# Late recurrence steps of a hybrid mixer: ScalarE scales the numerators into a scratch tile, VectorE adds all heads in one operation a step later

### What does this kernel compute?

```python
def step(carry, inp):                      # once per chunk and direction
    ...
    num = inter[..., None] * jnp.einsum('bhvd,bhtd->bhtv', c_prev, qc) + jnp.einsum('bhts,bhsv->bhtv', s, vc)
    den = inter * jnp.einsum('bhd,bhtd->bht', n_prev, qc) + jnp.sum(s, axis=-1)
    h_out = num / jnp.maximum(jnp.abs(den), jnp.exp(-m_t))[..., None]
    ...
    c_new = decay[..., None, None] * c_prev + jnp.einsum('bhsv,bhsd->bhvd', vc, wk)
...
h_f, st_f = mlstm_scan(q, k, v, log_i[0], log_f[0], st_f)
h_b, st_b = mlstm_scan(flip(q), flip(k), flip(v), flip(log_i[1]), flip(log_f[1]), st_b)
h = head_norm(h_f + jnp.flip(h_b, 2), norm_g).astype(p.dtype)
y_m = o * h
y = jnp.concatenate([y_g, y_m], axis=-1) @ w_out
```

### What does the change do?

In the late steps (s from 8 on), DVE makes the reciprocals only. ACT then multiplies the four heads of the numerators by them, out of PSUM into a scratch tile `htmp` with two places, and DVE adds all four heads of it to `hs` in one operation, one iteration later. The numerators of even late steps lie in banks 0 and 1, of odd ones in 4 and 5, and `back(s)` waits for the scaling of step s - 2 in place of the division of step s - 1. `htmp` lies where the first values of the context were. GpSimd's loads for the next stage wait for the last sum. The first 8 steps keep their form.

```diff
--- before.py
+++ after.py
@@ -233,6 +233,7 @@
         wk = region(WK, YG)
         et = wk("et", [P, 2, H, P])
         qs = wk("qs", [P, 2, H, P])
+        htmp = at(VTR, "htmp", [P, 2, H, P])
         vw = wk("vw", [P, 2, H, V1])
 
 
@@ -353,6 +354,8 @@
         h_done = sem("h_done")
         su_done = sem("su_done")
         state_up = sem("state_up")
+        rden_ready = sem("rden_ready")
+        h_scaled = sem("h_scaled")
         hstat_ready = sem("hstat_ready")
         hroot_ready = sem("hroot_ready")
         hscale_ready = sem("hscale_ready")
@@ -486,9 +489,13 @@
             a = 3 * R64 + n * ROWS + 32 * d
             return cols[:, a:a + H]
 
-        def num_view(b):
-
-            return ps[:, 4 + b, 0:2 * V1].rearrange("p (a v) -> p a v", v=V1)
+        def nbank(s):
+
+            return 0 if s >= NT and s % 2 == 0 else 4
+
+        def num_view(b, s=0):
+
+            return ps[:, nbank(s) + b, 0:2 * V1].rearrange("p (a v) -> p a v", v=V1)
 
         XS_TURNS = [len(range(i, NTC + NT, 4)) for i in range(4)]
 
@@ -572,6 +579,7 @@
             pool.wait_ge(su_done, NSU)
             pool.wait_ge(f_done, NS)
             pool.wait_ge(qs_done, NS)
+            pool.wait_ge(h_done, NS)
             pool.dma_start(wr[:], w_router[0].rearrange("(k p) n -> p k n", p=P)).then_inc(op_in, 16)
             for dst, src, s in ((grow, modrows[:, 0:D], op_in), (b2row, modrows[:, D:2 * D], op_in),
                                 (a2row, modrows[:, 2 * D:3 * D], op_in), (ffng, norm_ffn_g, op_in),
@@ -935,11 +943,20 @@
                                        ACT.Copy).then_inc(sk_c, 1)
                 if 1 <= s <= NS:
                     act.wait_ge(num_done, s)
-                    if s >= 3:
+                    if 3 <= s <= NT + 2:
                         act.wait_ge(h_done, s - 2)
+                    nb = nbank(s - 1)
                     act.activation(den[:, (s - 1) % 2, 0, :].rearrange("p (a b) -> p a b", a=2),
-                                   ps[:, 4:6, 0:2 * V1].rearrange("p a (b v) -> p a b v", v=V1)[:, :, :, P],
+                                   ps[:, nb:nb + 2, 0:2 * V1].rearrange("p a (b v) -> p a b v", v=V1)[:, :, :, P],
                                    ACT.Abs).then_inc(abs_done, 1)
+                if s > NT:
+                    if s > NT + 2:
+                        act.wait_ge(h_done, s - 2)
+                    act.wait_ge(rden_ready, s - NT)
+                    for h in range(H):
+                        last = act.activation(htmp[:, s % 2, h], num_view(h // 2, s - 1)[:, h % 2, 0:P], ACT.Copy,
+                                              scale=den[:, (s - 1) % 2, 2, h:h + 1])
+                    last.then_inc(h_scaled, 1)
                 if 1 <= s <= H:
                     act.activation(ygTh[:, s - 1], ygT[:, s - 1], ACT.Copy).then_inc(yg_hi, 1)
                 if s == NS - 1:
@@ -1293,10 +1310,16 @@
                 pe.wait_ge(qs_done, s + 1)
                 if s >= 2:
                     pe.wait_ge(state_up, s - 1)
-                if s >= 1:
+                if 1 <= s < NT:
                     pe.wait_ge(h_done, s)
+                if s == NT:
+                    pe.wait_ge(sk_c, 2 * NT)
+                if s == NT + 1:
+                    pe.wait_ge(h_done, NT)
+                if s >= NT + 2:
+                    pe.wait_ge(h_scaled, s - NT - 1)
                 for h in range(H):
-                    o = ps[:, 4 + h // 2, h % 2 * V1:(h % 2 + 1) * V1]
+                    o = num_view(h // 2, s)[:, h % 2, :]
                     mm(o, et[:, s % 2, h], vt[:, NTC + c0, h], True, False)
                     last = mm(o, qs[:, s % 2, h], state[:, d, h], False, True)
                 last.then_inc(num_done, 1)
@@ -1374,9 +1397,10 @@
             pe.wait_ge(state_up, NSU)
             pe.wait_ge(st_done, NS)
             pe.wait_ge(qs_done, NS)
+            pe.wait_ge(h_scaled, NT - 1)
             out_first(0, range(H))
-            pe.wait_ge(h_done, NS)
             out_first(1, range(2))
+            pe.wait_ge(h_scaled, NT)
             head_turn(0)
             head_turn(1)
             out_first(1, range(2, H))
@@ -1810,19 +1834,14 @@
                 dve.wait_ge(abs_done, s + 1)
                 dn = den[:, s % 2]
                 link(dve.tensor_tensor(dn[:, 1, :], dn[:, 0, :], col("E", d, c0), ALU.max))
-                link(dve.reciprocal(dn[:, 2, :], dn[:, 1, :]))
                 if j < NT // 2:
+                    link(dve.reciprocal(dn[:, 2, :], dn[:, 1, :]))
                     for b in range(2):
                         last = dve.tensor_tensor(hs[:, c0, 2 * b:2 * b + 2], num_view(b)[:, :, 0:P],
                                                  dn[:, 2, 2 * b:2 * b + 2].unsqueeze(2).to_broadcast([P, 2, P]), ALU.mult)
                     last.then_inc(h_done, 1)
                 else:
-                    for h in range(H):
-                        last = dve.scalar_tensor_tensor(out=hs[:, c0, h], in0=num_view(h // 2)[:, h % 2, 0:P],
-                                                        scalar=dn[:, 2, h:h + 1], in1=hs[:, c0, h],
-                                                        op0=ALU.mult, op1=ALU.add)
-                    link(last)
-                    dve.nop().then_inc(h_done, 1)
+                    dve.reciprocal(dn[:, 2, :], dn[:, 1, :]).then_inc(rden_ready, 1)
                 if s < NSU:
                     dve.wait_ge(su_done, s + 1)
                     a = 32 * d + c0
@@ -1832,6 +1851,12 @@
                                                         scalar=decb[:, a + 8 * h:a + 8 * h + 1], in1=upd,
                                                         op0=ALU.mult, op1=ALU.add)
                     last.then_inc(state_up, 1)
+            def add_head(s):
+
+                c1 = chunk(s)
+                dve.wait_ge(h_scaled, s - NT + 1)
+                dve.tensor_tensor(hs[:, c1], hs[:, c1], htmp[:, (s + 1) % 2], ALU.add).then_inc(h_done, 1)
+
             def head_stats(n):
 
                 c1 = ORDER[n]
@@ -1888,12 +1913,16 @@
                     if s >= 3:
                         dve.wait_ge(state_up, min(s - 2, NSU))
                     close_step(s - 1)
+                if s >= NT + 2:
+                    add_head(s - 2)
                 if 2 <= s <= H + 1:
                     k = s - 2
                     dve.wait_ge(yg_hi, k + 1)
                     dve.tensor_tensor(ygTl[:, k], ygT[:, k], ygTh[:, k].bitcast(F32), ALU.subtract).then_inc(yg_lo, 1)
                 if s >= NS - 1:
                     out_low(s - NS + 1)
+            add_head(NS - 1)
+            dve.wait_ge(h_done, NS)
             head_stats(0)
             out_low(2)
             for n in range(1, 4):
```

### What does the profiler show before the change?

The page is one execution under the profiler, slowest core; times in us unless marked ns, Lnnn a source line. Parts: engine busy times, 40 slices in busy tenths (PEclk is TensorE's granted clock), DMA queues, the critical chain, the costliest instruction groups (busy, mean ns, idle before and its releaser), DMA issues.

```text
span 1794.9 us, 21845 instructions
## 1 busy us (share of the span) xinstructions
PE 1671.7 (93%) x8224; PEld 1368.6 (76%) x8224; DVE 1348.8 (75%) x1305; ACT 1043.0 (58%) x960; POOL 146.4 (8%) x137
## 2 busy tenths in 40 slices
PE   5989999999889609999999999999999999999995
PEld 2579997888767508888888888888888888888884
DVE  2556543417854488889888898888898898899897
ACT  5253122236432307777777777777777777777775
POOL 3001100002100000101101101001011011011010
PEclk9899999999989859999999999999999999999998
DMA  9115631021222628999999999999999999999996
GB/s 340 55 33 158 194 106 48 24 70 48 85 82 100 251 83 325 359 390 383 369 398 372 372 395 371 380 390 369 381 390 368 384 387 369 388 387 366 389 378 243
DMA packets 204424, 492.81 MB, mean 275 GB/s; under 512 B 5700, under 2 KB 18792, under 8 KB 204376
## 3 DMA queue, kind: packets, MB, share of 16 engines
q1 hardware_dynamic: 188128, 436.35, 65.4%
q0 software_dynamic: 13248, 47.09, 8.7%
q10 hardware_dynamic: 3000, 8.70, 1.2%
HBM read 471.07 MB, written 21.05 MB: 274 GB/s over the span
## 4 chain that ended last, share of the span: by engine, by line
PE 87%; DVE 8%; ACT 2%; issue 1%; DMA 1%; ACTq 0%; DVEq 0%; POOL 0%; POOLq 0%
PE ps L1073 83%; PE ps L1479 2%; PE ps L1442 1%; DVE topi L1966 1%; DVE topv L1965 1%; DVE affT L1968 1%; DVE hs L1821 1%; DVE ring L2049 1%; PE ps L1091 0%; PE ps L1398 0%; ACT h2T L969 0%; DVE wl L2016 0%; ACT hs L909 0%; DVE bns L1839 0%; DVE wol L1873 0%
## 5 line engine op out<-in xcount | busy, mean ns | idle before, releaser
L2016 DVE TENSOR_TENSOR wl<-ring,wh 128x2048 fp32r<-128x2048 f32 x384 | 877.8, 2290 | 111.0 <-ACT wh L1017 110.8
L1017 ACT ACTIVATE wh<-ring 128x2048 fp32r<-128x2048 f32 x384 | 736.9, 1920 | 286.5 <-PE ps L1073 286.5
L1073 PE MATMUL ps<-wh,xel 128*128 128x512 f32 x1024 | 408.1, 398 | 1.4 <-DVE xel L1996 1.4
L1073 PE MATMUL ps<-wh,xeh 128*128 128x512 f32 x1024 | 401.6, 392 | 0.0
L1073 PE MATMUL ps<-wl,xeh 128*128 128x512 f32 x1024 | 400.9, 392 | 0.0
L1073 PEld LDWEIGHTS ps<-wh,xeh 128*128 128x128 f32 x1024 | 192.5, 188 | 45.0
L1073 PEld LDWEIGHTS ps<-wh,xel 128*128 128x128 f32 x1024 | 192.6, 188 | 42.7 <-DVE xel L1996 1.8
L1073 PEld LDWEIGHTS ps<-wl,xeh 128*128 128x128 f32 x1024 | 192.7, 188 | 41.1
L1073 PE MATMUL ps<-wh,hidl 128*128 128x512 f32 x512 | 204.0, 398 | 0.0
L1073 PE MATMUL ps<-wh,hidh 128*128 128x512 f32 x512 | 200.8, 392 | 0.0
L1073 PE MATMUL ps<-wl,hidh 128*128 128x512 f32 x512 | 200.3, 391 | 0.0
(11 more groups left out here) (367 smaller groups left out, 1997.6 us busy)
## 6 DMA issues: line engine op xcount, KB each, us to landing
ring<-in_w_gate_e SPq DMA_DIRECT2D x64, 2048.0 KB, 8.6
ring<-in_w_up_e SPq DMA_DIRECT2D x64, 2048.0 KB, 8.2
ring<-in_w_down_e SPq DMA_DIRECT2D x64, 2048.0 KB, 10.0
mbw<-in_w_mod POOLq DMA_DIRECT2D x32, 512.0 KB, 5.1
hpr<-in_w_in SPq DMA_DIRECT2D x12, 1024.0 KB, 5.4
moda<-in_w_mod SPq DMA_DIRECT2D x4, 2048.0 KB, 19.6
xs<-in_x POOLq DMA_DIRECT2D x8, 512.0 KB, 7.0
wor<-in_w_out SPq DMA_DIRECT2D x2, 2048.0 KB, 8.1
```

The lines of the kernel that those rows point to most:

```text
L1017: act.activation(whv[m % 4], eview(m), ACT.Copy).then_inc(hi_done, 1)
L1073: return pe.matmul(o, l, r, start=start, stop=stop)
L2016: dve.tensor_tensor(wlv[m % 4], eview(m), whv[m % 4].bitcast(F32), ALU.subtract).then_inc(lo_done, 1)
```

### How long did it take before?

| what | value |
|---|---|
| three runs | 1795.26, 1795.7 and 1799.47 us, median 1795.7 us |
| the profiled execution | 1796.74 us, its span 1794.9 us, mean granted PE clock 0.972 |
| busy over the span | PE 1671.7 us (93%), DVE 1348.8 us (75%), ACT 1043.0 us (58%), POOL 146.4 us (8%) |
| chain that ended last | PE 87%, DVE 8%, ACT 2% |
| stretch 449 to 478 us (late steps), 29 us | PE 23.88 us, DVE 25.42 us, ACT 10.17 us, POOL 8.28 us busy, clock 1.00 |
| stretch 478 to 508 us (statistics, first output products), 30 us | PE 29.10 us, DVE 25.46 us, ACT 17.34 us busy, clock 1.00 |

### What happened to the run time?

The kernel needs nearly the same time, 0.37% less.

In runs on one chip, the changed kernel took 1791.31 us (median of 9, 1787.88 to 1793.78) against 1797.09 us (median of 9, 1794.27 to 1800.08) for the kernel before. The medians are 5.78 us apart, 0.32%. The ratio estimated from all runs is 0.9963, with a 95% interval of 0.9952 to 0.9974: faster by 0.37%, between 4.7 and 8.6 us. The profiled execution took 1793.0 us, its span is 1791.2 us and its mean granted clock 0.970.

The account below looks back on a forecast made before the run. The prediction took VectorE to bound the late steps, with TensorE's work and a new two-engine loop at 3.6 us next. About 2.3 us from late steps and 1 us at the scan's end gave 1795.7 - 3.3 = 1792.4 us, range 1790.2 to 1795.0.

Parts of the forecast that it names:

- VectorE sets the pace, its step of 4.08 us is filled: Late steps: VectorE's division and sum, state update, qs, et and denominators were said to fill the whole 4.08 us step.
- TensorE's own work is 3.6 us: Late steps: TensorE's work, 4.08 less 0.48 us of waiting, was said to keep VectorE's full relief from arriving.
- A loop of exponentials, products, denominators and scaling of 3.6 us: Late steps after the change: new loop between ScalarE and VectorE, 1.14 + 0.6 + 0.4 + 1.14 + 0.3 us, 3.6 in all.
- The price of the scaling: Late steps: ScalarE's scaling was put at about 1.14 us, if it costs what the exponentials do.
- The 0.3 us for handovers: Late steps: some 0.3 us allowed for handovers in the new loop between two engines.
- VectorE needs about 3.4 us: Late steps: 1.27 us comes off VectorE and one addition of 0.62 us goes back, leaving about 3.4 us per step.
- 0.43 us for each of five to six steps, 2.3 us: Late steps: each falls to about 3.65 us, 0.43 less, about 2.3 us over the five to six at this pace.
- 1 us at the end of the scan: Last step: TensorE no longer waits 2.06 us for the division; weight copies, scaling and addition leave 1 us gained.
- The gain arrives in full, and the later parameter loads cost nothing: After the scan: about 3.3 us should arrive at the end; GpSimd's later parameter loads have room and cost nothing.

### Why was the prediction right in its direction and too small in its size?

**The main cause.** The kernel before had two limits on a late step that lay 0.16 us apart. One was a loop through the single pair of numerator banks: numerators 2.0 us, absolute values and maximum, reciprocal, division on VectorE, and only then the next numerators, 4.08 us in all. The other was VectorE's own work, 3.92 us. The change lifts both at once, and the step falls to TensorE's 3.36 us. The late step shows it: 4.08 us before; 3.92 with the second pair of banks alone; 4.09 with ScalarE's scaling and the late addition but one pair of banks; 3.36 with all. The scan, from the first `qs` (the scaled queries) to the first statistics, takes 73.55, 71.20, 73.24 and 68.40 us in these four kernels. The parts alone give 2.35 and 0.31 us, together 5.15 us. Of the 2.35 us of the banks alone, 1.27 are in the step from 14 to 15, where the last numerators no longer wait for a division, and 0.79 in the five full steps. The measured ratio, 0.9963 (4.7 to 8.6 us), covers the 5.15 us.

**"VectorE sets the pace, its step of 4.08 us is filled": the step that failed as an explanation.** The durations of VectorE's operations added up to the step, and the prediction took that for proof. VectorE's 4.08 us held a short wait for the denominators that shows as no idle time in the timeline: their maximum started 0.75 us after the start of the operation before it, and 0.60 us once there were two pairs of banks, when the same operations took 3.92 us. A reader of that sum alone would have moved work to ScalarE and kept the banks, which gained 0.31 us of scan and nothing that the whole time shows (ratio 1.0006, interval 0.9996 to 1.0016). That the forecast of the complete change was not spoiled by this was luck: the change does both.

**"TensorE's own work is 3.6 us": mis-sized, 3.36.** It was worked out as 4.08 us less 0.48 us of idle time. Idle time before a matmul is counted from the modelled end of the one before. In the step without a gap the next numerators start 0.23 us after the last factor matmul starts, which is drawn 0.40 us long, and their first pair is drawn 0.38 us long in place of 0.46. These 0.17 and 0.08 us are the missing quarter microsecond.

**"A loop of exponentials, products, denominators and scaling of 3.6 us": mis-sized, and not a limit.** The price of the scaling was right: four heads in 1.14 us out of PSUM, with a factor per partition, as the exponentials. The 0.3 us for handovers was too much, because ScalarE starts the next exponentials 1.0 us after the scaling starts. That loop goes round in at most 3.36 us, the measured step. With half the scaling and half the addition left out, the step stayed 3.36 us and TensorE ran on without a gap, so it does not bind.

**"VectorE needs about 3.4 us": slightly high.** It fits into the 3.36 us with about 0.1 us to spare, an estimate: its next operation starts 0.32 us after the reciprocal, where the division started 0.21 us after it before. So VectorE lies close behind TensorE.

**"0.43 us for each of five to six steps, 2.3 us": measured 4.71.** A step at full pace gained 0.72 us, the five from 9 to 14 together 3.49. The entry to the late steps gained as well, 0.29 us from step 7 to 8 and 0.93 us from 8 to 9. The first comes from the fresh banks: with the second pair alone this step took 3.36 us too, with one pair 3.66. The second needs both parts: 4.29 us before, 4.28 with the banks alone, 4.03 with one pair and ScalarE's scaling, 3.36 with all. The sum had no term for either.

**"1 us at the end of the scan": measured 0.45.** The reason was right, the size was not. The last numerators no longer wait 2.06 us for a division, but ScalarE copies two weight tiles first (2.02 us from 472.06) and only comes to the last denominators at 473.95 us. VectorE waits 1.64 us for the first copy, and before the last addition, at 476.31 us, it still does the addition of the step before and another operation on the weights. The chain that ended last goes through the first copy and these operations. The banks alone, with no scaling on ScalarE, gained 1.27 us in the step to 15, against 0.35 us here.

**"The gain arrives in full, and the later parameter loads cost nothing": right.** From the first statistics to the end of the span, 1314.0 us before and 1314.2 after. GpSimd's first load now starts at 477.61 us in place of 473.93.

**The whole.** The forecast was 3.3 us of gain and 1792.4 us; the median of 1791.31 us lies in the range of 1790.2 to 1795.0. But the gain is 5.15 us by the trace and 0.37% by the runs. That is more than the 0.3% to which only a chance of 0.09 was given, though the interval, 0.26 to 0.48%, reaches below 0.3%. The kernel before measured 1797.09 us in the comparison, not 1795.7. The range held by luck in part: set from 1797.09 it would have been 1791.6 to 1796.4, and 1791.31 lies just outside.

The Trainium skill, page "Perfetto Trace Analysis", section "Matmuls", says that independent groups of matmuls should go round several PSUM banks, so that ScalarE or VectorE empties one while the next is filled. The trace agrees with a condition: the second pair alone took a late step from 4.08 to 3.92 us only, because VectorE's own work came next, and to 3.36 us once VectorE was relieved as well. The same page, section "Optimizing Scalar/DVE Operations", says that ScalarE and VectorE pay an overhead for each instruction and that grouping into larger operations helps a saturated engine. The trace agrees in part: to the start of the next operation an addition of four heads takes 0.60 us and, with two heads left out, 0.33 us, so about 0.06 us of each do not depend on the size, an estimate from these two. Four divisions with addition took 1.27 us to the start of the state update, one addition of all heads 0.61 us; but the division is another operation and reads PSUM, and no run shows how much of this fall comes from the grouping.

### What carries over to other kernels?

When an engine's operations fill a step, look also for a loop that goes through another engine and a buffer and closes in the same time. Here both were within 0.16 us of each other: lifting one gave 0.16 us of a step, lifting the other nothing, and both gave 0.72. Moving work to a second engine paid here because the first did not stand still for the result. Fetched one iteration later it cost VectorE no wait; fetched at once, ahead of the state update, VectorE waited up to 1.27 us in every step and the scan became 2.0 us longer than before the move. And take an engine's own time from a stretch in which it runs without a gap, not from the step less the idle time.

### What did the runs show of the hardware that was not expected?

A gap of 0.48 us before a matmul was worth 0.72 us of step: the idle time that the profile shows left out the 0.17 us by which consecutive matmuls overlap and the 0.08 us that a restarted pair takes longer.

The part ahead of the scan, the same in all kernels, came to its end at 406.44 to 408.64 us in six profiled executions. That is up to 2.2 us of difference in single spans. It does not go with the change: the changed kernel reached that point at 408.62 us, the runs with one pair of banks and with the addition at once, which are the same up to there, at 406.44 and 406.83. It is why the spans before and after (3.7 us apart) and the scans (5.15 us apart) disagree. The cause of this spread was not looked into.
